# First weight block in halves, transposes of the memory rows behind a block, and multiplications of ones at the start

### What does this kernel compute?

```python
def hybrid_layer(x, mem, w_in, b_forget, w_mem_kv, w_out, ln_gain, ln_bias):
...
    kv = jnp.einsum('bmd,dn->bmn', mem, w_mem_kv)     # mem 256 x 2048, w_mem_kv 2048 x 1024, for each of 2 layers
    k_mem, v_mem = jnp.split(kv, 2, axis=-1)
...
```

### What was edited?

Four things change. The first piece of the memory rows and the first weight block are loaded in two halves, each with a semaphore of its own for the first half, and ScalarE rounds block 0 in two halves between units 0 and 1. TensorE starts the first half of block 0 when unit 0 and the first half of the weights are ready. The transposes of units 2b + 2 and 2b + 3 stand behind block b instead of ahead of it. Ahead of the first transposes TensorE multiplies a tile of ones, 128 x 128 by 128 x 128 in float32, 24 times.

```diff
                 if k[0] in ("mk", "mv"):
-                    pe.wait_ge(xt_ready, first)
+                    pe.wait_ge(xt_ready, 1 if c.blocks[i] == 0 else first)
...
                 def with_high(start, stop):
-                    pe.wait_ge(high_ready, g + 1)
+                    if g:
+                        pe.wait_ge(high_ready, g + 1)
+                    else:
+                        pe.wait_ge(high_first, 1)
                     for t, kt, s in tiles:
+                        if g == 0 and (t, s) == (2, 0):
+                            pe.wait_ge(xt_ready, 2)
+                            pe.wait_ge(high_ready, 1)
...
             def mem_unit(u):
-                pe.wait_ge(mem_landed[u // 2], 16)
+                pe.wait_ge(mem_landed[u // 2] if u else mem_first, 16)
                 transpose_unit(("memT", u), x, 256 * u)
 
 
+            pe.wait_ge(spin_ready, 1)
+            for _ in range(24):
+                pe.matmul(sbank[:, 0:P], sc[:, 0, 0, 0:P], sc[:, 0, 0, 0:P], start=True, stop=True)
             pe.wait_ge(ident_landed, 16)
             mem_unit(0)
             mem_unit(1)
             for b in range(LAYER0):
+                weight_block(b)
 
                 for u in (2 * b + 2, 2 * b + 3):
                     if u < 8:
                         mem_unit(u)
-                weight_block(b)
...
             for u in range(8):
                 unit_high(("memT", u), yh[:, 2 * u:2 * u + 2, :])
-                if u % 2:
+                if u == 0:
+                    act.wait_ge(raw_first, 16)
+                    act.activation(part(high, 0)[:, 0:2, :], part(raw, 0)[:, 0:2, :], ACT.Copy).then_inc(high_first, 1)
+                if u == 1:
+                    act.wait_ge(raw_landed[0], landed[0])
+                    act.activation(part(high, 0)[:, 2:4, :], part(raw, 0)[:, 2:4, :], ACT.Copy).then_inc(high_ready, 1)
+                elif u % 2:
                     round_block(u // 2)
...
+            dve.memset(sc[:, 0, 0, :], 1.0).then_inc(spin_ready, 1)
             for u in range(8):
                 unit_low(("memT", u), yh[:, 2 * u:2 * u + 2, :], yl[:, 2 * u:2 * u + 2, :], u + 1)
...
             mem_rows = a["mem"][0].rearrange("(s p) d -> p s d", p=P)
+            sp.dma_start(x[:, :, 0:256], mem_rows[:, :, 0:256]).then_inc(mem_first, 16)
+            c0 = chunk_at[0][0]
+            rows0 = c0.w[0:c0.nk * P, :].rearrange("(t p) n -> p t n", p=P)
+            sp.dma_start(part(raw, 0)[:, 0:2, :], rows0[:, 0:2, c0.col:c0.col + c0.width]).then_inc(raw_first, 16)
+
...
-                    sp.dma_start(dst, rows[:, :, col:col + c.width]).then_inc(landed_in, 16)
+                    t0 = 2 if g == 0 else 0
+                    sp.dma_start(dst[:, t0:, :], rows[:, t0:, col:col + c.width]).then_inc(landed_in, 16)
...
-                    at = slice(CW * g, CW * g + CW)
+                    at = slice(CW * g + (256 if g == 0 else 0), CW * g + CW)
                     sp.dma_start(x[:, :, at], mem_rows[:, :, at]).then_inc(mem_landed[g], 16)
```

More of the change, by code:

```diff
@@ L355, in build @@
             sig_ready vraw_ready hT_ready conv_step low_pool yc_ready csq_ready cn_ready silu_ready ch_ready ct_ready
-            relu_ready fsq_ready fin_ready out_done dve_done norm_dve rows_half""".split()
+            relu_ready fsq_ready fin_ready out_done dve_done mem_first raw_first high_first spin_ready norm_dve rows_half""".split()
         (ident_landed, tables_landed, rows_landed, rowp_landed, rowf_landed, high_ready,
@@ L363, in build @@
          conv_step, low_pool, yc_ready, csq_ready, cn_ready, silu_ready, ch_ready, ct_ready, relu_ready,
-         fsq_ready, fin_ready, out_done, dve_done, norm_dve, rows_half) = (sem(n) for n in names)
+         fsq_ready, fin_ready, out_done, dve_done, mem_first, raw_first, high_first, spin_ready, norm_dve, rows_half) = (sem(n) for n in names)
         mem_landed, x_landed = ([sem(f"{n}_landed{i}") for i in range(4)] for n in ("mem", "x"))
```

### What does the profiler show before the change?

One profiled execution on the slowest core, in us unless ns is written; L12 is line 12 of the kernel. 1 busy time (PEld: TensorE's weight loads), 2 busy tenths in 40 slices (PEclk: granted clock), 3 DMA queues, 4 the chain that ended last, 5 costly groups with the idle time before them and its releaser, 6 DMA issues.

```text
span 2185.7 us, 29517 instructions
## 1 busy us (share of the span) xinstructions
PE 2151.5 (98%) x11780; PEld 1865.1 (85%) x11780; DVE 1281.3 (59%) x1866; ACT 1105.2 (51%) x1536; POOL 402.3 (18%) x176
## 2 busy tenths in 40 slices
PE   8999999999999999999999999999999999999998
PEld 7888988888988898888888888788888888888886
DVE  5544438765576337856586676666555555555556
ACT  4444554554364555545455455646535534544543
POOL 0000333432000333442006876000000000000000
PEclk9999999999999999999999999999999999999999
DMA  8666555655666555665656655545666666656664
GB/s 280 194 179 186 162 153 156 182 165 174 193 187 189 158 155 155 177 177 165 190 167 196 190 180 161 185 149 174 192 193 191 187 194 191 191 192 194 187 194 139
DMA packets 324375, 394.65 MB, mean 181 GB/s; under 512 B 20320, under 2 KB 252384, under 8 KB 323472
## 3 DMA queue, kind: packets, MB, share of 16 engines
q1 hardware_dynamic: 322592, 383.20, 58.4%
q0 software_dynamic: 1648, 9.58, 1.2%
HBM read 390.63 MB, written 2.10 MB: 180 GB/s over the span
## 4 chain that ended last, share of the span: by engine, by line
PE 94%; DVE 3%; ACT 1%; issue 1%; DMA 1%; SPq 0%; DVEq 0%; ACTq 0%
PE acc L661 35%; PE acc L678 18%; PE acc L680 12%; PE acc L665 11%; PE acc L666 11%; PE acc L663 1%; PE acc L644 1%; PE tb L590 1%; PE obank L763 1%; PE tb L741 1%; PE sbank L731 1%; DVE low L479 1%; PE sbank L789 1%; ACT high L903 0%; PE sbank L730 0%
## 5 line engine op out<-in xcount | busy, mean ns | idle before, releaser
L903 ACT ACTIVATE high<-raw 128x1024 fp32r<-128x1024 f32 (+1 forms) x729 | 763.3, 1050 | 790.1 <-PE acc L661 204.1
L479 DVE TENSOR_TENSOR low<-raw,high 128x1024 fp32r<-128x1024 f32 (+1 forms) x569 | 705.2, 1241 | 625.3 <-ACT high L903 622.4
L661 PE MATMUL acc<-xhl,high 128*128 128x512 f32 x3200 | 773.1, 393 | 4.0 <-ACT cb L1201 2.2
L661 PEld LDWEIGHTS acc<-xhl,high 128*128 128x128 f32 x3200 | 588.3, 189 | 118.7 <-ACT cb L1201 2.6
L479 POOL TENSOR_TENSOR low<-raw,high 128x1024 fp32r<-128x1024 f32 x160 | 394.7, 2471 | 732.9 <-ACT high L903 732.7
L678 PE MATMUL acc<-xhl,low 128*128 128x256 f32 x3200 | 434.7, 286 | 2.6 <-DVE low L479 1.9
L678 PEld LDWEIGHTS acc<-xhl,low 128*128 128x128 f32 x3200 | 415.3, 191 | 18.8 <-DVE low L479 2.1
L665 PE MATMUL acc<-high,yhl 128*128 128x512 f32 (+1 forms) x1044 | 383.5, 374 | 1.4 <-DVE work L1576 1.4
L666 PE MATMUL acc<-high,yhl 128*128 128x512 f32 (+1 forms) x1044 | 382.0, 372 | 0.0
L680 PE MATMUL acc<-low,yhl 128*128 128x512 f32 (+1 forms) x1044 | 243.9, 374 | 0.5 <-DVE yhl L1679 0.2
L665 PEld LDWEIGHTS acc<-high,yhl 128*128 128x128 f32 x1044 | 196.7, 188 | 36.4 <-DVE work L1576 1.8
(11 more groups left out here) (214 smaller groups left out, 1352.7 us busy)
## 6 DMA issues: line engine op xcount, KB each, us to landing
raw<-in_w_in SPq DMA_DIRECT2D x336, 512.0 KB, 3.7
raw<-in_w_ff SPq DMA_DIRECT2D x256, 512.0 KB, 4.1
raw<-in_w_out SPq DMA_DIRECT2D x91, 512.0 KB, 4.5
raw<-in_w_mem_kv SPq DMA_DIRECT2D x32, 512.0 KB, 5.1
raw<-in_w_out SPq DMA_DIRECT2D x10, 256.0 KB, 2.7
x_nat<-in_mem SPq DMA_DIRECT2D x4, 512.0 KB, 7.6
x_nat<-in_x POOLq DMA_DIRECT2D x4, 512.0 KB, 5.9
yf<-in_ln_gain POOLq DMA_DIRECT2D x2, 1024.0 KB, 5.0
```

Of the source, the lines that this page charges most:

```text
L479: eng.tensor_tensor(part(low, g), part(raw, g), part(high, g).bitcast(F32), ALU.subtract).then_inc(ready, 1)
L661: ins = pe.matmul(acc[:, 2 * (c.acc % 2) + s, :], wh[:, t, at], vhl, start=first, stop=last)
L903: act.activation(part(high, g), part(raw, g), ACT.Copy).then_inc(high_ready, 1)
```

### What were the times without the change?

| what | before |
|---|---|
| time, median of 3 | 2187.97 us (2185.53 to 2189.09) |
| the profiled execution's own time | 2188.47 us |
| its span in the trace | 2185.7 us |
| TensorE matmul busy | 2151.5 us (98%) |
| VectorE busy | 1281.3 us (59%) |
| ScalarE busy | 1105.2 us (51%) |
| TensorE's share of the chain that ended last | 94% |
| 512-column matmuls of block 0 start | 10.57 us |

### What was expected?

TensorE, with 94% of the chain of waits, was taken to bound the kernel. Block 0's 3.5 us saving and waits of 3.9, 2.6 and 3.9 us gave +4.8 us, 2192.8; predicted 2193.0 us, range 2189.0 to 2199.5.

### What happened to the run time?

The edit cost 0.54% of the run time.

The changed kernel takes 2199.86 us (median of 5, 2197.7 to 2200.85). The kernel before, run beside it, takes 2185.94 us (2185.36 to 2189.09). The ratio is 1.0054, 95% interval 1.0044 to 1.0065: slower by 0.54%, in microseconds 13.9 by the medians. In the two profiled executions the spans are 2185.7 and 2198.1 us, 12.4 us apart.

A forecast was written before the change was run, and what follows sets the result against it.

The forecast's parts named there:

- The waits: Before blocks 1, 2 and 3: TensorE stands 3.9, 2.6 and 3.9 us for transposed rows, 10.4 us together.
- 30.5 and 25.8: End of block 3 in us, with the change and before it; the prediction took the sum as +4.8 us.
- The ones and the halves: Kernel start: ones bring full speed at about 6.2 us, block 0 ends at 11.7 instead of 15.2, 3.5 us saved.
- The clock: Blocks after waits of three microseconds: clock may drop again, half speed costs some 2.8 us each, about 2198.
- 2192.8: Whole kernel: forecast sum in us with +4.8 us from the first blocks, before any fall of the clock.
- Nothing later absorbs it: After the first 26 us: TensorE hardly idles, so the start's gain or loss reaches the end whole.
- The strongest way to not slower: Start: ones end early, halves finish block 0 by about 9.9 us, leaving +3.0 us, 2191.0; within 0.2% had chance 0.35.

The follow-up runs named there:

- The four other kernels: Kernel before with only the transposes moved: 1.0064; changed kernel with old order: 1.0007, without the ones: 1.0053, with 12 more ones in each long wait: 1.0041.

### Why was the prediction right in direction and too small?

**The cause.** The kernel became 0.54% slower because the transposes of a block's memory rows were moved behind the block ahead, which leaves TensorE with nothing to do while ScalarE and VectorE prepare the next block. This part of the change alone, put into the kernel before, made it 0.64% slower (0.52 to 0.76); the whole change without this part left it where it was (ratio 1.0007, 0.9998 to 1.0016). At the start of the low matmuls of blocks 4 and 5, the mark from here on, the changed kernel is 11.14 us late: 8.95 us from the new order at full clock (7.6 us of added waits and, for the most part of the rest, one pair of transposes that used to stand ahead of block 0), 3.16 us from the clock that falls to half behind two of the waits, less 0.97 us by which block 0 is done sooner.

**The waits: right.** The prediction took 3.9, 2.6 and 3.9 us from the first transpose of a pair to the start of its block, from the one place in the kernel before where TensorE all but waited for them. Measured were 4.06 (14.04 to 18.10), 2.96 (22.40 to 25.36, part of it at half clock) and 4.07 (28.23 to 32.30). With TensorE kept multiplying ones in the two long waits, so that the clock stayed up, they were 4.07, 2.81 and 4.07: 10.95 us against 10.4. Most of the 0.55 us is a reading: the rows used have 22.76 - 18.68 = 4.08 us, which the prediction took as 3.9. The rows of another stage priced this well; the same engines do the same steps there in the same order. (The prediction's difference of 30.5 and 25.8 is 4.7 us, not 4.8, which changes nothing.)

**The ones and the halves: the size was off by 2.5 us.** The prediction had the ones end near 6.5 us, at the pace of the transposes, and block 0 done 3.5 us sooner. They ended at 8.93 us, and the transposes behind block 0 started 0.97 us sooner (14.04 against 15.01). The step that failed is the pace of the ones. From their end to the end of block 0 the prediction counted 5.2 us, and 5.3 were measured (8.93 to 14.20), so nothing else in this term was off by much. In the trace the 24 multiplications stand as 48 instructions, two for each, while eight transposes of the same 128 columns stand as eight. At full clock 12 of these multiplications took 2.84 us where eight transposes took 1.04, so one costs 0.24 us against 0.13 for a transpose. The kernel before showed it already: its float32 score product of 128 columns is issued once for each of 32 heads and stands there as 64 instructions of 270 to 276 ns. The count was there to be read. So the ones held TensorE 4.65 us beyond the moment at which it could have begun: without them the first transposes started at 4.11 instead of 8.76 us. The kernel without them ended up the same (38.62 against 38.58 us at the mark), since it ran block 0 and all of block 1 at half clock.

**The clock: the right mechanism, left out of the sum.** The prediction named the fall of the clock behind a wait of 3 us as what could come on top, at some 2.8 us for a block, and put nothing for it into its sum. Both waits of 3.03 us were followed by a stretch of 3.4 us at a granted clock of 0.50, the one of 1.77 us was not. With TensorE kept busy in the two waits, the clock stayed at 1.00 and 3.16 us came back, 1.6 us for each fall. A value of that size belonged into the sum: 2192.8 plus it, plus the 2.5 us by which the saving at block 0 was too large, plus 0.55 for the waits, is 2199.0 us. The kernel before at its forecast time of 2187.97 plus the measured 11.14 is 2199.1.

The Trainium skill, "TensorE: Matmul & The Clock Gate", section "HAM oscillation — how this bites in real kernels", describes a like case: bursts of matmuls that are short against the wait for the next operands let the clock gate close, and each next burst starts at half rate. The trace agrees in the falls behind the waits, two behind two of 3.03 us, and differs in where they begin: TensorE took up its work at full clock and fell 1.2 and 0.6 us later. On the page the waits are for DMA, here for ScalarE and VectorE.

**Nothing later absorbs it: right.** The changed kernel is 11.14 us late at 38.58 us, 11.1 at 612 and 11.1 at 1470.

**The rest: one more stretch at half clock, and its cause is open.** From the mark to the end the profiled executions take 2158.3 us in the kernel before and 2159.5 in the changed one. Between 100 and 2170 us the changed kernel has three stretches at half clock (at 1159, 1473 and 1504 us) and the kernel before two (at 1147 and 1492). The four other kernels fit: from the mark to the end it is 2158.0 us with the two waits filled, which also has two stretches, and 2159.3 to 2159.4 us in the three that have three. The changed kernel with the transposes back ahead of the block is one of these, and it is not late at the mark, so the third stretch does not need the new order. The stretches follow idle times of TensorE that every kernel here has (single waits of 1.1 to 2.6 us), and behind the same idle time the clock fell in one execution and not in another. Why was not tested, and so no shortest harmful wait can be read from these traces. By the medians 2.8 of the 13.9 us lie behind the mark; the third stretch is 1.3 of them, and the other 1.5 are less than the interval of the ratio leaves open (1.0044 to 1.0065, or 9.6 to 14.2 us).

**The other side.** The strongest way to not slower was a block 0 done by 9.9 us, with +3.0 us left. With the ones in front of it the first transposes alone ended at 9.80 us, and block 0 at 14.20. The prediction of 2193.0 us had the direction; the range ended at 2199.5, 0.4 us below the median.

### What carries over to other kernels?

Work that feeds a block through other engines has to be issued early enough for its whole path: price it from the first instruction on the feeding engine to the operand's readiness (4.1 us here, against blocks of 2.9 us), and see what the bottleneck engine does meanwhile. One block ahead was enough here but for 0.26 us. A wait of about 3 us on TensorE cost 1.6 us more than itself by the clock, and 2.8 us more where block 0 had run at half clock; put that into the sum, and where the wait can't be removed, try filling it, which gave back 3.16 us here. Warming multiplications in front of the first work gave nothing here, as they ended 4.65 us after that work could have begun; fewer of them were not run. Count their instructions, not their calls, and compare with the landing of the first operand.

### What did the runs show of the hardware?

- A float32 multiplication of 128 columns shows as two matmul instructions and takes 0.24 us at full clock (12 in 2.84 us), about twice a float32 transpose of 128 columns (eight in 1.04 us).
- The same ones, begun at 1.19 us in three kernels, took 7.74, 7.35 and 7.21 us: the clock did not rise at the same moment in each (their instructions stand 6 or 7 to the microsecond at first, and 11 or 12 from 6 us on in the first kernel, from 5 us on in the other two). The Trainium skill, "TensorE: Matmul & The Clock Gate", section "What's actually happening", has the gate's observation run freely, not from a kernel's start, so that the point of the rise varies from run to run. The three lengths agree with that.
- Before the first change of the clock the windows print a granted clock of 1.00, though eight 512-column matmuls took 3.66 us and later 1.83 us. At the start of these kernels the clock has to be read from durations.
